# Output projection of the attention layer: the product P3 moves to fifth place and into two banks of its own

**Profile.** The page is one execution under the profiler, slowest core; times in us unless marked ns, Lnnn a source line. Parts: engine busy times, 40 slices in busy tenths (PEclk is TensorE's granted clock), DMA queues, the critical chain, the costliest instruction groups (busy, mean ns, idle before and its releaser), DMA issues.

```text
span 2337.9 us, 30729 instructions
## 1 busy us (share of the span) xinstructions
PE 2290.1 (98%) x11554; PEld 1901.4 (81%) x11554; DVE 1756.7 (75%) x2439; ACT 1158.8 (50%) x1701; POOL 345.9 (15%) x346
## 2 busy tenths in 40 slices
PE   8999999999999999999999999999999999999997
PEld 6878877878888888887888888888888888888885
DVE  7888798875857669887596866897568667788548
ACT  4344455366435445636654544553655445554463
POOL 2311210222010110112201001110210110011132
PEclk9999999999999999999999999999999999999998
DMA  8787668653725435865484454585257345455323
GB/s 307 268 297 242 231 224 285 211 201 124 272 92 168 144 124 176 294 221 180 138 287 134 162 168 130 174 276 189 72 191 261 127 135 162 128 189 161 119 89 127
DMA packets 130899, 437.06 MB, mean 187 GB/s; under 512 B 13825, under 2 KB 18449, under 8 KB 130753
## 3 DMA queue, kind: packets, MB, share of 16 engines
q1 hardware_dynamic: 113088, 369.28, 47.7%
q0 software_dynamic: 17664, 65.83, 8.0%
HBM read 373.45 MB, written 57.41 MB: 184 GB/s over the span
## 4 chain that ended last, share of the span: by engine, by line
PE 83%; DVE 9%; DMA 4%; issue 3%; ACT 1%; SPq 0%; POOL 0%; DVEq 0%; ACTq 0%; POOLq 0%
PE accs L674 23%; PE accs L676 22%; PE accs L675 22%; PE bank L674 3%; PE bank L676 3%; PE bank L675 3%; DVE w_lo L1403 2%; PE bank L780 1%; PE bank L965 1%; PE bank L949 1%; PE bank L886 1%; PE bank L931 1%; DMA stage<-t_prep 1%; DMA stage<-w_qk 1%; PE accs L820 1%
## 5 line engine op out<-in xcount | busy, mean ns | idle before, releaser
L1403 DVE TENSOR_TENSOR w_lo<-stage,w_hi 128x1024 fp32r<-128x1024 f32 x524 | 643.8, 1236 | 330.0 <-ACT w_hi L1040 329.3
L1040 ACT ACTIVATE w_hi<-stage 128x1024 fp32r<-128x1024 f32 x524 | 550.3, 1055 | 482.6 <-PE accs L676 173.7
L674 PE MATMUL accs<-w_hi,xs 128*128 128x512 f32 x1136 | 450.5, 397 | 9.1 <-ACT sg L1045 6.4
L676 PE MATMUL accs<-w_hi,xs 128*128 128x512 f32 x1136 | 444.2, 391 | 0.0
L675 PE MATMUL accs<-w_lo,xs 128*128 128x512 f32 x1136 | 443.6, 390 | 0.0
L674 PEld LDWEIGHTS accs<-w_hi,xs 128*128 128x128 f32 x1136 | 213.9, 188 | 56.6 <-issue 12.1
L676 PEld LDWEIGHTS accs<-w_hi,xs 128*128 128x128 f32 x1136 | 213.8, 188 | 45.3
L675 PEld LDWEIGHTS accs<-w_lo,xs 128*128 128x128 f32 x1136 | 214.1, 188 | 42.3
L674 PE MATMUL accs<-x_hi,w_hi 128*128 128x512 f32 (+1 forms) x640 | 244.4, 382 | 1.9 <-DVE qT L1827 1.5
L2102 POOL TENSOR_TENSOR rstd<-ve,half 128x1 f32<-128x1 f32 x96 | 79.5, 829 | 1120.8 <-DVE ve L1473 880.3
L676 PE MATMUL accs<-x_hi,w_lo 128*128 128x512 f32 (+1 forms) x640 | 236.8, 370 | 0.0
(11 more groups left out here) (207 smaller groups left out, 3780.8 us busy)
## 6 DMA issues: line engine op xcount, KB each, us to landing
stage<-t_prep SPq DMA_DIRECT2D x208, 512.0 KB, 3.7
stage<-w_vg SPq DMA_DIRECT2D x100, 512.0 KB, 3.5
stage<-w_qk SPq DMA_DIRECT2D x64, 512.0 KB, 3.5
stage<-w_swa SPq DMA_DIRECT2D x64, 512.0 KB, 3.9
t_prep<-t_buf POOLq DMA_DIRECT2D x28, 1024.0 KB, 5.7
stage<-w_ro SPq DMA_DIRECT2D x48, 512.0 KB, 3.5
cs<-rope_t SPq DMA_DIRECT2D x16, 1024.0 KB, 7.8
t_buf<-w_vg POOLq DMA_DIRECT2D x32, 512.0 KB, 9.4
```

The source lines that it names most:

```text
L674: mm(dst, lhs[0], rhs[0], start=start, stop=False, skip_group_check=reopened)
L676: return mm(dst, lhs[1], rhs[0], start=False, stop=stop, skip_group_check=reopened)
L1040: copy(w_hi[:, RING[g] % HS], stage[:, RING[g] % LS], ACT.Copy).then_inc(w_hi_made, 1)
L1403: nc.vector.tensor_tensor(w_lo[:, RING[g] % LS], stage[:, RING[g] % LS], w_hi[:, RING[g] % HS].bitcast(F32), sub).then_inc(w_split, 1)
```

**Starting point.**

| | before |
|---|---|
| time, median of 3 runs | 2338.75 us |
| time of the profiled execution | 2340.16 us |
| its span | 2337.9 us |
| TensorE busy | 2290.1 us, 98% |
| VectorE busy | 1756.7 us, 75% |
| ScalarE busy | 1158.8 us, 50% |
| GpSimd busy | 345.9 us, 15% |
| mean granted clock of TensorE | 0.994 |
| last matmul of the last block begins | 2320.78 us |
| end of VectorE's last operation | 2334.55 us |

**Reference program.**

```python
def post_norm(res, out, g, b):
    z = DN_ALPHA * res.astype(jnp.float32) + out.astype(jnp.float32)
    mu = z.mean(-1, keepdims=True)
    var = jnp.square(z - mu).mean(-1, keepdims=True)
    z = (z - mu) * lax.rsqrt(var + LN_EPS) * g.astype(jnp.float32) + b.astype(jnp.float32)
    return z.astype(res.dtype)

def swa_layer(x, w_in, w_out, sinks, k_band, v_band, bias, key_valid):
    ...
    o = o.reshape(bsz, s, SWA_WIDTH)
    return (o * jax.nn.silu(gate)) @ w_out

def reference(x, ...):
    for i in range(DEPTH):
        ...
        x = post_norm(x, out, ln_gain[i], ln_bias[i])
    return x
```

**Change tried.** P3 is computed fifth, before P7, into banks 4 and 5, and is read out of there (`third_onto_z`); since it no longer lies on P5, P5's banks are also added to tiles 0 and 1 by an operation of its own, at SO+8. P7 is sixth, P4 seventh. One sum that feeds P3 moves from SO+5 to SO+3. In the last block tiles 0 and 1 take the row sums and squares that the other blocks use, and their norm stands in VectorE's program after SO+10 and SO+11; ScalarE's and GpSimd's parts of the last norm go away, but for the inverse roots. The last tile's scaling and its store are in two halves. The loads of two of the next block's operands are swapped. The retention projection keeps its work under a new name (`ret_sums`).

```diff
-ORDER = {"vg": VG_ORDER, "ro": OUT_ORDER, "so": OUT_ORDER}
+SO_ORDER = ("P1", "P2", "P6", "P5", "P3", "P7", "P4")
...
-PAIRS += [("so", 0, q, i) for q in OUT_ORDER for i in range(2)]
+PAIRS += [("so", 0, q, i) for q in SO_ORDER for i in range(2)]
...
+FILLS = [[p for p, (kind, _, q, i) in enumerate(PAIRS)
+          if i == 0 and (kind, q) != ("so", "P3") and (q is None or (q in IN_X) == (c == X_BANKS))] for c in range(2)]
...
-SUM_LOADS = {SO + 10: 1, SO + 12: 0, 1: 2, 3: 3}
+SUM_LOADS = {SO + 10: 1, SO + 12: 3, 1: 0, 3: 2}
...
                 sp.wait_ge(ln_dve, 8 * s + NT + t + 1)
-                if s == NS - 1 and t < NT - 1:
-                    sp.wait_ge(ln_pool, t + 1)
-                sp.dma_start(out[s * SB + t * P:s * SB + (t + 1) * P, :], z[:, t, :]).then_inc(stored[t // 2], 16)
+                if s == NS - 1 and t == NT - 1:
+                    sp.dma_start(out[rows, 0:512], z[:, t, 0:512]).then_inc(stored[t // 2], 16)
+                    sp.wait_ge(ln_dve, 8 * s + NT + t + 2)
+                    sp.dma_start(out[rows, 512:D], z[:, t, 512:D]).then_inc(stored[t // 2], 16)
+                else:
+                    sp.dma_start(out[rows, :], z[:, t, :]).then_inc(stored[t // 2], 16)
...
+                apart = (kind, q) == ("so", "P3")
+                if apart and i == 0:
+                    pe.wait_ge(s_read, NPR * (s + 1))
+                    pe.wait_ge(pT_copied, NU * (s + 1))
                 for j in range(2):
                     m, js = bank_of(q, j), slice(j * P, (j + 1) * P)
-                    if i == 0:
+                    dst = bank[4 + j][:] if apart else acc[m]
+                    if i == 0 and not apart:
                         need(pe, acc_free[m], prior(s, p, m))
...
+            def third_onto_z(s, t):
+
+                dve.wait_ge(products, full(s, SO + 9, t))
+                dve.wait_ge(dve_chain, chain[0])
+                zs = z[:, t, 512:D]
+                nc.vector.scalar_tensor_tensor(out=zs, in0=zs, scalar=1.0, in1=bank[4 + t][:], op0=ALU.mult, op1=add,
+                                               accum_out=zsum[:, t, 1:2]).then_inc(p3_read, 1)
...
+            def swa_sums(s, p):
+
+                i = p - SO
+                if i == 2:
+                    onto_z(s, SO + 1, "P1", 0, 0)
+                if i == 4:
+                    for t in range(2):
+                        more_z_sum(s, SO + 3, "P2", "P1", t, 0)
+                if i == 6:
+                    onto_z(s, SO + 5, "P6", 0, 1)
+                if i == 8:
+                    dve.wait_ge(products, full(s, SO + 7, 1))
+                    dve.wait_ge(acc_free[0], emptied(s, first_pair("so", 0, "P6"), 1))
+                    mark(nc.vector.tensor_tensor(z[:, 0:2, 512:D], z[:, 0:2, 512:D], accs[:, 2:4, :], add))
+                    onto_z(s, SO + 7, "P5", 2, 1)
+                if i == 10:
+                    for t in range(2):
+                        third_onto_z(s, t)
+                    for t in range(2):
+                        centre(s, t)
+                if s == NS - 1:
+                    return
+                if i == 12:
+                    for t in (2, 3):
+                        more_z_sum(s, SO + 11, "P7", "P5", t, 1)
+                if i == 13:
+                    for t in (2, 3):
+                        onto_z(s, SO + 13, "P4", t, 0, 1)
+                    for t in (2, 3):
+                        centre(s, t)
...
+            def last_seventh(s, t):
+
+                more_z(s, SO + 11, "P7", "P5", t, 1, 1)
+                half_stats(s, "so", "P7", t, 1)
+
+            def last_sum(s, t):
+
+                onto_z(s, SO + 13, "P4", t, 0, 1)
+                ln_begin(s, 1, t)
+
+            def last_upper(s, t):
+
+                dve.wait_ge(gb_loaded, 32 * (2 * s + 2))
+                add_epsilon(s, t)
+                mark(nc.vector.scalar_tensor_tensor(out=z[:, t, :], in0=z[:, t, :], scalar=zmean[:, t:t + 1],
+                                                    in1=gb[:, 0, :], op0=sub, op1=ALU.mult))
+                ln_bias(s, 1, t)
...
+                last_sum(s, 2)
+                ln_gain(2)
+                last_sum(s, 3)
+                ln_bias(s, 1, 2)
                 ln_gain(3)
-                ln_bias(s, 1, 3)
+                dve.wait_ge(dve_chain, chain[0])
+                dve.wait_ge(rstd_ready, 24 * s + 16 + NT + 4)
+                for c in range(2):
+                    cols = slice(c * 512, (c + 1) * 512)
+                    nc.vector.scalar_tensor_tensor(out=z[:, 3, cols], in0=z[:, 3, cols], scalar=rstd[:, 3:4],
+                                                   in1=gb[:, 1, cols], op0=ALU.mult, op1=add).then_inc(ln_dve, 1)
...
-                    if p in (SO, SO + 2, SO + 5):
+                    if p in (SO, SO + 2, SO + 3):
...
-                    if p == last_tail:
-                        for t in (2, 3):
-                            half_stats(s, "so", "P7", t, 1)
-                        last_norm(s)
                     if p in (SO + 10, SO + 12):
                         if s + 1 < NS:
                             split_x(s + 1, (p - SO - 10) // 2)
                         make_lo(ahead(g))
+                    if s == NS - 1 and p == SO + 10:
+                        last_upper(s, 0)
+                    if s == NS - 1 and p == SO + 11:
+                        last_seventh(s, 2)
+                        last_upper(s, 1)
+                    if s == NS - 1 and p == SO + 12:
+                        last_seventh(s, 3)
+                        last_norm(s)
```

More of the change, by code:

```diff
@@ L97 @@
 X_BANKS, Y_BANKS = 0, 1
-FILLS = [[p for p, (_, _, q, i) in enumerate(PAIRS) if i == 0 and (q is None or (q in IN_X) == (c == X_BANKS))]
-         for c in range(2)]
+FILLS = [[p for p, (kind, _, q, i) in enumerate(PAIRS)
+          if i == 0 and (kind, q) != ("so", "P3") and (q is None or (q in IN_X) == (c == X_BANKS))] for c in range(2)]
 def prior(s, p, m):
@@ L228 @@
 S3A, S3B, S2A, S4A, S1A, S2B, S1B, S4B = range(1, 9)
-SO_SPLITS = {SO - 2: (0,), SO - 1: (1, 2), SO + 1: (3,), SO + 3: (4,), SO + 4: (5,), SO + 6: (6,), SO + 7: (7,)}
+SO_SPLITS = {SO - 2: (0,), SO - 1: (1, 2), SO + 1: (3,), SO + 3: (4,), SO + 5: (5,), SO + 6: (6,), SO + 7: (7,)}
 TURN_BANK = (4, 6, 7, 4)
@@ L386, in build @@
         var_ready, rstd_ready, nmr_ready = signal("var_ready"), signal("rstd_ready"), signal("nmr_ready")
-        r_normed, gated, z_normed = signal("r_normed"), signal("gated"), signal("z_normed")
-        ln_dve, ln_pool = signal("ln_dve"), signal("ln_pool")
+        r_normed, gated = signal("r_normed"), signal("gated")
+        ln_dve = signal("ln_dve")
         z_shifted, z_squared = signal("z_shifted"), signal("z_squared")
@@ L396, in build @@
         g0_gated = signal("g0_gated")
+        p3_read = signal("p3_read")
         og_pool, og_dve = signal("og_pool"), signal("og_dve")
@@ L490, in build @@
                     ("P2", 1, lambda: o_part(0, 6, 8), 2, 4), ("P6", 6, lambda: s2_tmp[:], 0, 4),
-                    ("P5", 4, lambda: o_part(0, 0, 4), 0, 4), ("P7", 3, lambda: s3_tmp[:], 0, 4),
-                    ("P3", 7, lambda: o_part(0, 4, 8), 0, 4), ("P4", 5, lambda: o_part(1, 4, 8), 0, 4)]
+                    ("P5", 4, lambda: o_part(0, 0, 4), 0, 4), ("P3", 7, lambda: o_part(0, 4, 8), 0, 4),
+                    ("P7", 3, lambda: s3_tmp[:], 0, 4), ("P4", 5, lambda: o_part(1, 4, 8), 0, 4)]
         X_SUM_SLOT = (3, 4, 5, 7)
@@ L552, in store @@
             def store(s, t):
+                rows = slice(s * SB + t * P, s * SB + (t + 1) * P)
                 sp.wait_ge(ln_dve, 8 * s + NT + t + 1)
-                if s == NS - 1 and t < NT - 1:
-                    sp.wait_ge(ln_pool, t + 1)
-                sp.dma_start(out[s * SB + t * P:s * SB + (t + 1) * P, :], z[:, t, :]).then_inc(stored[t // 2], 16)
+                if s == NS - 1 and t == NT - 1:
[4 more added lines that the diff above has]
+                    sp.dma_start(out[rows, :], z[:, t, :]).then_inc(stored[t // 2], 16)
             def store_state(H):
@@ L596, in _ @@
                         n = SUM_LOADS[p]
-                        sp.wait_ge(products, used(to_load * NP - 1 if p < SO else s * NP + (SO + 9 if n == 0 else SO + 7)))
+                        sp.wait_ge(products, used(to_load * NP - 1 if p < SO else s * NP + (SO + 9 if n == 3 else SO + 7)))
                         wait_sums_stored(sp, to_load)
@@ L665, in _ @@
                 store(NS - 1, t)
-            for half_stored in stored:
-                sp.wait_ge(half_stored, 32 * NS)
+            sp.wait_ge(stored[0], 32 * NS)
+            sp.wait_ge(stored[1], 32 * NS + 16)
         @block.tensor
@@ L760, in strassen_pair @@
                     if i == 0:
-                        pe.wait_ge(so_split, 8 * s + {"P1": 1, "P2": 2, "P6": 4, "P5": 5, "P7": 6, "P3": 7, "P4": 8}[q])
+                        pe.wait_ge(so_split, 8 * s + {"P1": 1, "P2": 2, "P6": 4, "P5": 5, "P3": 6, "P7": 7, "P4": 8}[q])
                     elif q == "P2":
```

(111 more changed lines are left out.)

**Predicted.** The prediction took TensorE to bound the kernel, with VectorE as good as full in the output projection. Waits of +10.4 us and an end of -3.5 us summed to +6.9 us, so 2345.6 us, between 2340.5 and 2348.5.

**After the run.** About level: a run takes 0.47% more time than it did.

| | before | changed |
|---|---|---|
| time, median of 6 runs each | 2337.61 us (2333.38 to 2338.89) | 2347.86 us (2344.1 to 2350.5) |
| ratio to before | | 1.0047 (95%: 1.0034 to 1.0059) |
| time of the profiled execution | 2340.16 us | 2347.11 us |
| its span | 2337.9 us | 2345.2 us |
| first matmul of the last output projection to the end | 55.9 us | 53.2 us |

A forecast was written before the change was run, and what follows sets the result against it.

The forecast's parts named there:

- The wait: Output projections of the first three blocks: TensorE stands about 3.5 us before P4 until VectorE has read P7.
- What the wait costs: First three blocks: the waits cost their length alone, never given back by later stages, +10.4 us.
- The end: Last block, where VectorE sets the end: its work ends 3.0 us earlier, halved store some 0.5 us, together -3.5 us.
- VectorE's term: Last block: VectorE's new list ends at 2331.6 instead of 2334.55, 3.0 us earlier, two norms running under the products.
- The sum: Whole kernel: the three blocks' waits and the shorter end together give +6.9 us, 2345.6 us.
- The way to the other side: First three blocks: VectorE reaches P7's first half in time, TensorE never waits, only the shorter tail is left, 2335.2 us.

**Why the prediction was wrong in its sum.**

The main cause of the slower kernel is that P4 now follows P7 in the same two banks, and VectorE reads P7 too late. TensorE stands for 3.4 us in each of the first three blocks, and for some us behind that it works at half its clock. With VectorE's read of P7 moved ahead of its other work, and one w_lo (the low part of a weight pair) made earlier with it, the kernel went from 2347.86 us, 1.0047 of the kernel before, to 2334.62 us, 0.9995 of it, and the three output projections from 17.0 us over those of the kernel before to 0.6 us.

*The wait: right.* The forecast laid VectorE's new order out with the old durations and had TensorE wait 3.5 us for P7's read, in each of three blocks. The trace has 3.38, 3.42 and 3.41 us, and names that read as what ended them.

*What the wait costs: mis-sized.* This is the step that failed. The forecast priced the three waits at their length, 10.4 us, with nothing for the matmuls behind them. The three projections got longer by 17.0 us: 10.2 us of waits, 6.3 us of matmuls at the halved clock (the 24 matmuls of P4 took 7.15, 7.15 and 8.29 us where they had taken 5.44), and 0.5 us over. With 15 unused matmuls in the place of each wait, P4 came as late to within 0.2 us, but the granted clock was 1.00 behind them in all three blocks and the kernel took 2342.92 us, 4.9 us less. With the wait cut to 1.1 us the clock did not fall, and the kernel took 2335.45 us, 1.0000 of the kernel before. The trace of the kernel before held this price already: in the key and value stages of its first two blocks, waits of 2.8 and 2.4 us for weights made the stage 3.8 and 3.3 us longer than the changed kernel's, with a granted clock of 0.50 for 3.4 us behind each.

*The end: right in its mechanism, a little too good.* The forecast gave 3.0 us to VectorE's shorter tail and 0.5 us to the halved store. From the last projection's first matmul to the end the kernel went from 55.9 to 53.2 us, 2.7 us less: 1.9 us on VectorE, 0.8 us on the store, whose 0.5 us had been given without a row behind it. VectorE's term missed the two waits of 0.52 us for the inverse roots of the upper tiles, which no other work fills.

*The sum.* The forecast was +6.9 us, 2345.6 us with a range up to 2348.5. The measured +0.47% is 11 us, which on the 2338.75 us that the forecast started from makes about 2350 us. That the spans of the two profiled executions differ by 7.3 us, close to the forecast, is in good part luck: the kernel before lost 3.8 us more there in the key and value stage of block 1, which comes before the first output projection and took between 6.81 and 11.75 us in the five traces of this study. It lost 3.3 us more in that of block 2, which one trace of each kernel can't tell from an effect of the change. As a steady gain this is not borne out: with VectorE's read moved ahead, the kernel's stages would then make 5.4 us less than before, and the interval of its times allows 3.3 us. Stage by stage the change costs 17.0 - 2.7 = 14.3 us. The timed ratio, 1.0034 to 1.0059, is 8 to 14 us. With the milder fall of the clock in all three blocks the stages give 3 x 5.3 - 2.7 = 13.2 us, inside that. How often the fall was mild in the timed executions, of which only the mean granted clock of the whole run is on record (0.993 to 0.996), stays open. So does what makes the key and value stage vary; in the kernel before, ScalarE waited 4.3 and 4.1 us there for the load of the weights.

*The way to the other side*, that VectorE would come in time and only the shorter tail would be left, did not happen. Where it was made to happen, the tail's 2.7 us did not show as a difference from the kernel before that the times can tell from zero (0.9995, 0.9986 to 1.0005).

**What to carry to other kernels.**

When two products that use the same accumulator are put next to each other, look up where the read between them stands in the other engine's program: an engine that is always busy reads late by all that is written before it, here 8.7 us of work, and moving the read up took away 16.4 us of the 17.0 us that the projections had lost. Price a long wait of TensorE with the slower matmuls behind it, and not by its length alone: here 3.4 us of waiting cost 5.3 to 6.4 us, and 1.1 us cost 1.4. Where two profiled executions are compared, compare them stage by stage, and begin with the stages that the change cannot have touched: here one of them alone hid 3.8 us of a loss of 14.3 us.

**What the runs showed of the hardware that was not expected.**

Behind a wait of 3.4 us TensorE's matmuls of 512 columns start 0.43 us apart for a stretch, which is the level of 1.2 GHz (512 / 1.2 = 427 ns), and then 0.23 us apart again, the level of 2.4 GHz; the mean granted clock of the stretch was 0.76 twice and 0.64 once, so the same wait costs differing amounts. In the kernel before it was 0.50 for 3.4 us behind waits of 2.8 and 2.4 us. Behind waits of 1.1 us, and behind 3.5 us filled with matmuls whose result nobody reads, it stayed at 1.00. The Trainium skill, in "TensorE: Matmul & The Clock Gate", section "Part 1: The HAM clock gate", tells of these two levels and that activity of the engine releases the higher one; the trace agrees, with 0.43 and 0.23 us between matmuls behind the same wait.
